# A two-layer diffusion backbone on eight cores: a convolution pass on ScalarE, and the front of attention beside the down projection

## The edit

Four parts of the program are moved, and the arithmetic of the results stays.

- Start: the modulation tiles arrive in pairs (shift and scale of the same chunks), the coefficients are formed by pairs of chunks, and the normalised first half is written into eight buffers of its own, so it needs no modulation tile; the first matmul group waits chunk by chunk.
- Recurrent block: ScalarE does the first scaling of the convolution (with its bias) from PSUM, VectorE the taps; both first inputs are projected before the first gates and the gelu projections after them; gelus run two at a time in odd rounds; the product of gate and input is formed before the square root is there.
- Attention's front: during the down projection of the second half, key/value tiles 0 to 3 and query tiles 0 and 1 are projected, two products of them after each of four down chunks, with their squares, norm and rotary, and the keys are turned. The keys of the second half come between the first items of the scores, normed by pairs of tiles. Squares of four query heads are one ScalarE pass and one VectorE reduction where there were four passes with an accumulating read; key squares move from GpSimd to ScalarE.
- Buffers: attention borrows 4 of the weight slots where it borrowed 7, and the down weights and the projection weights are planned into fixed parts of the slots. The wait for freed output banks is taken bank by bank.

```diff
+                    xn0 = [sb(f"xn0_{i}", [128, H], F32, es) for i in range(DC)]
...
+        FIRST_MODS = [0, 4, 1, 5, 2, 6, 3, 7]
+        for i, m in enumerate(FIRST_MODS):
+            plan(("mod", m), (0, -1, i))
...
+                plan(("dn", f, do), (st, 2, do),
+                     range(NUNIT) if f != 2 else range(NUNIT - 4) if do < 4 else range(NUNIT - 4, NUNIT))
...
+        GATES_AT_LRU = [[0, 1], [3], [2], [5], [4], [7], [6], []]
+        for dc in range(2):
+            plan(("wix", dc), (1, -1))
         for dc in range(DC):
-            if dc + 1 < DC:
+            if 2 <= dc + 1 < DC:
                 plan(("wix", dc + 1), (1, dc))
             for m in range(MOD_AT_LRU[dc], MOD_AT_LRU[dc + 1]):
                 plan(("mod", m), (1, dc))
-            if dc + 3 < DC:
-                plan(("wig", dc + 3), (1, dc))
+            for n_ in GATES_AT_LRU[dc]:
+                plan(("wig", n_), (1, dc))
...
-        lend(NUNIT - 7, "att tiles", (4, 8))
-        for n_ in range(6):
-            plan(("wq", n_), (4, 5 if n_ < 4 else 1))
+        for n_ in (4, 5, 0, 1, 2, 3):
+            plan(("wq", n_), (4, 5 if n_ < 4 else 1), range(NUNIT - 4))
+        lend(NUNIT - 4, "att tiles", (4, 8))
...
+                        if f == 0 and k == 0 and g == 0:
+                            PE.wait_ge(h_at[s], dc + 1)
...
+                    lag = 2 if f == 2 and tt == 1 else 1
+                    if do >= lag:
+                        pe_sumsq(s + 1, tt, do - lag)
+                    elif do == 0 and tt > 0:
                         pe_sumsq(s + 1, 0, 7)
                     if tt == 0:
                         for m in mods_down(f, do):
                             pe_mod(m)
-                    if f == 2 and tt == 1 and 2 <= do < 4:
-                        pe_ckT(do - 2)
+                    if f == 2 and tt == 1:
+                        pe_front(do)
...
             inproj(0, 0)
-            for dc in (0, 2, 1):
-                inproj(dc, 1)
+            inproj(1, 0)
             for dc in range(DC):
                 gates(dc)
-                if dc + 1 < DC:
+                if 2 <= dc + 1 < DC:
                     inproj(dc + 1, 0)
                 pe_mods(MOD_AT_LRU[dc], MOD_AT_LRU[dc + 1], 4)
-                if dc + 3 < DC:
-                    inproj(dc + 3, 1)
+                for n_ in GATES_AT_LRU[dc]:
+                    inproj(n_, 1)
...
+        def pe_front(do):
+            if do == 1:
+                pe_ckT(0)
+                pe_ckT(1)
+            elif do == 2:
+                pe_kv(0)
+                pe_kv(1)
+            elif do == 3:
+                pe_kv(2)
+                pe_kv(3)
+            elif do == 4:
+                pe_q(0, 0)
+                pe_q(0, 1)
+            elif do == 5:
+                pe_q(1, 0)
+                pe_q(1, 1)
+            elif do == 6:
+                pe_turn_k(0)
+            elif do == 7:
+                pe_turn_q(0)
...
+            pe_sumsq(s, 1, 6)
             pe_sumsq(s, 1, 7)
-            q_half(1, 0)
-            q_half(1, 1)
+            pe_turn_q(1)
             banks.skip.clear()
-            for tc in range(4):
-                kv(tc)
-            turn_q(0)
-            for tc in range(4, 8):
-                kv(tc)
-            turn_q(1)
-            between = {(0, 2): lambda: turn_k(0), (0, 6): lambda: turn_k(1),
-                       (0, 8): lambda: q_half(2, 0, 7), (0, 10): lambda: q_half(2, 1, 7),
-                       (1, 2): lambda: turn_o(0), (1, 3): lambda: turn_q(2, 7),
-                       (1, 4): lambda: q_half(3, 0, 7), (1, 6): lambda: q_half(3, 1, 7),
-                       (1, 10): lambda: turn_q(3, 7)}
+            between = {(0, 2): lambda: pe_kv(4, 7), (0, 3): lambda: pe_kv(5, 7),
+                       (0, 4): lambda: pe_kv(6, 7), (0, 5): lambda: pe_kv(7, 7), (0, 6): lambda: pe_turn_k(1, 7),
+                       (0, 7): lambda: pe_q(2, 0, 7), (0, 9): lambda: pe_q(2, 1, 7),
+                       (1, 2): lambda: turn_o(0), (1, 3): lambda: pe_turn_q(2, 7),
+                       (1, 4): lambda: pe_q(3, 0, 7), (1, 6): lambda: pe_q(3, 1, 7),
+                       (1, 10): lambda: pe_turn_q(3, 7)}
             for G in range(2, 6):
-                between[G, 0] = lambda G=G: q_half(G + 2, 0, 7)
+                between[G, 0] = lambda G=G: pe_q(G + 2, 0, 7)
                 between[G, 2] = lambda G=G: turn_o(G - 1)
-                between[G, 4] = lambda G=G: q_half(G + 2, 1, 7)
-                between[G, 10] = lambda G=G: turn_q(G + 2, 7)
+                between[G, 4] = lambda G=G: pe_q(G + 2, 1, 7)
+                between[G, 10] = lambda G=G: pe_turn_q(G + 2, 7)
...
+            o_freed = [None] * 3
             def pv(i):
                 G, kc = i // KC, i % KC
                 g = G % 2
                 if kc == 0:
                     for bo in range(3):
                         b, n, freed = banks.take(("o", G, bo), freed=(o_at, 3 * G + bo + 1), fixed=4 + bo, counts=bo < 2)
-                        if freed:
-                            PE.wait_ge(*freed)
+                        o_freed[bo] = freed
                 PE.wait_ge(p_at, i + 1)
                 if i == 0:
                     PE.wait_ge(v_ones, 1)
                     PE.wait_ge(cv_in, 32)
                 if G == 0 and kc >= 4:
-                    PE.wait_ge(kvraw_at, 2 * (kc - 3))
+                    PE.wait_ge(kvraw_at, 3 * (kc - 3))
                 for a in range(8):
+                    if kc == 0 and a % 3 == 0 and o_freed[a // 3]:
+                        PE.wait_ge(*o_freed[a // 3])
...
+                if s == N_ATT:
+                    act_front(dc)
+            act_rstd(s, 1)
...
-            gelu(0)
+            def conv_own(dc):
+                p, s_full, n = pair(("x", dc))
+                ACT.wait_ge(s_full, n)
+                if dc >= 2:
+                    ACT.wait_ge(lru_at, LRU_STEP * (dc - 2) + 1)
+                ACT.activation(out=xc[dc % 2][:], in_=p[:], func=AF.Identity, bias=convb_sb[:, dc:dc + 1],
+                               scale=convw_sb[:, 1, dc:dc + 1]).then_inc(c0_at, 1)
+            conv_own(0)
+            conv_own(1)
             for dc in range(DC):
                 k = dc % 2
-                for n_ in range(dc + 1, min(dc + 3, DC)) if dc % 2 == 0 else ():
+                for n_ in (dc - 1, dc) if dc % 2 == 1 else ():
...
+                if 2 <= dc + 1 < DC:
+                    conv_own(dc + 1)
...
+        def act_q(tc, hf):
+            i = tc * 2 + hf
+            p, s_full, n = whole(("q", tc, hf))
+            ACT.wait_ge(s_full, n)
+            ACT.wait_ge(qred_at, i)
+            ACT.activation(out=qsq[:], in_=p[:].rearrange("p (a d) -> p a d", a=4), func=AF.Square).then_inc(qsq_at, 1)
+        def act_q_rstd(tc, hf):
+            i = tc * 2 + hf
+            S = ssqq[tc % 2][:, hf * 4:hf * 4 + 4]
+            ACT.wait_ge(qred_at, i + 1)
+            ACT.activation(out=S, in_=S, func=AF.Ln, bias=eps_sb[:, 0:1], scale=1.0 / HD).then_inc(qrs_at, 1)
+            ACT.wait_ge(qrs_at, 2 * i + 1)
+            ACT.activation(out=S, in_=S, func=AF.Exp, scale=-0.5).then_inc(qrs_at, 1)
+        def act_kv(tc):
+            p, s_full, n = whole(("kv", tc))
+            ACT.wait_ge(s_full, n)
+            if tc == 4:
+                ACT.wait_ge(kssq_at, 2)
+                ACT.wait_ge(rope_at, 20)
+            ACT.activation(out=kvst[tc // 4][:, tc % 4, :], in_=p[:], func=AF.Copy).then_inc(kvraw_at, 1)
+            ACT.activation(out=Vt[:, 4 + tc, :, 0:HD], in_=p[:, 256:512].rearrange("p (g d) -> p g d", g=NKV),
+                           func=AF.Copy).then_inc(kvraw_at, 1)
+            ACT.activation(out=ksq[:, tc % 4, :], in_=p[:, 0:256], func=AF.Square).then_inc(kvraw_at, 1)
+        def act_k_rstd(p):
+            S = ssqk[:, p * 4:(p + 1) * 4]
+            ACT.wait_ge(kssq_at, p + 1)
+            ACT.activation(out=S, in_=S, func=AF.Ln, bias=eps_sb[:, 0:1], scale=1.0 / HD).then_inc(krs_at, 1)
+            ACT.wait_ge(krs_at, 2 * p + 1)
+            ACT.activation(out=S, in_=S, func=AF.Exp, scale=-0.5).then_inc(krs_at, 1)
+        def act_front(do):
+            if do == 2:
+                act_kv(0)
+                act_kv(1)
+                act_k_rstd(0)
+            elif do == 3:
+                act_kv(2)
+                act_kv(3)
+                act_k_rstd(1)
+            elif do == 4:
+                act_q(0, 0)
+                act_q_rstd(0, 0)
+            elif do == 5:
+                act_q(0, 1)
+                act_q_rstd(0, 1)
+                act_q(1, 0)
+                act_q_rstd(1, 0)
+            elif do == 6:
+                act_q(1, 1)
+                act_q_rstd(1, 1)
...
+            exps(0, 1)
             for dc in range(DC):
                 act_apply(s, 1, dc)
-            for tc in range(4):
-                kv(tc)
-            k_rstd(0)
+            exps(1, 4)
             for tc in range(4, 8):
-                kv(tc)
-            k_rstd(1)
```

(170 more changed lines are left out.)

338 lines of the change are left out of this document (122 added, 216 removed).

## The computation

```python
def sub_in(x, g, m, sidx):
    shift, scale = m[:, sidx, 0], m[:, sidx, 1]
    return rmsnorm(x, g[sidx]) * (1 + scale[:, None, :]) + shift[:, None, :]
def swiglu(h, w_gu, w_down):
    gt, up = jnp.split(h @ w_gu, 2, axis=-1)
    return (jax.nn.silu(gt) * up) @ w_down
# recurrent block: four taps, two gates per direction, two scans, gelu branch
xb, yb = jnp.split(xn @ w_in, 2, axis=-1)
xc = centred_dwconv(xb, conv_w, conv_b)
log_a = LRU_C * r * jax.nn.log_sigmoid(lam)       # r, i: sigmoids of gate matmuls of xc
a = jnp.exp(log_a)
u = jnp.sqrt(-jnp.expm1(2.0 * log_a)) * (i * xc)
y = (hf + hb) * jax.nn.gelu(yb)                   # hf, hb: scans forward and backward
# attention
q, k, v = qkv_heads(xn, w_qkv, q_g, k_g)          # q and k RMS-normalised by head
qs, ks_ = apply_axial_rope(qs, cos, sin), apply_axial_rope(ks_, cos, sin)
o = softmax(q k^T / sqrt(128)) v                  # 512 cached keys + 1,024 own
```

## Where the time went without the edit

| | |
|---|---|
| median of 3 | 1533.17 us |
| the profiled execution's own time, its span | 1533.53 us, 1532.5 us (cores 1524.6 to 1532.5) |
| PE busy (TensorE) | 1324.9 us, 86% |
| ACT busy (ScalarE) | 548.2 us, 36% |
| DVE busy (VectorE) | 531.5 us, 35% |
| chain that ended last | PE 70%, DVE 13%, ACT 9%, issue 4%, DMA 3% |
| stages, from the span's start | start to 56.5, first FFN to 300, recurrent block to 520, two FFNs to 1013, attention to 1271, last FFN to the end |

### Profiler output for the unedited kernel

How to read it: one execution, slowest core, us unless ns; L and a number is a source line. 1 busy time by engine, 2 the same in 40 slices (tenths; PEclk the granted TensorE clock), 3 DMA queues, 4 the chain that set the end, 5 groups by cost and what they waited for, 6 DMA issues and landing times.

```text
span 1532.5 us, 21414 instructions; the slowest of 8 cores (1524.6 to 1532.5 us)
## 1 busy us (share of the span) xinstructions
PE 1324.9 (86%) x7702; PEld 653.8 (43%) x7702; DVE 531.5 (35%) x860; ACT 548.2 (36%) x798; POOL 125.1 (8%) x237
## 2 busy tenths in 40 slices
PE   4699999776757899999999999886677889999996
PEld 2344444322223344444445444354455544444444
DVE  2411212239997421111222211335333453111123
ACT  4511112358874521112231121335566664111112
POOL 1111100011111000000001110001000010000000
PEclk9799999977767899999999999997889999999998
DMA  8997850127888665530549994123000319553002
GB/s 191 172 173 134 140 84 14 28 43 119 137 131 135 108 110 94 100 68 14 97 69 151 167 167 80 21 42 83 1 1 1 56 23 144 98 107 57 1 13 98
DMA packets 41662, 133.14 MB, mean 87 GB/s; under 512 B 7704, under 2 KB 10960, under 8 KB 41432
## 3 DMA queue, kind: packets, MB, share of 16 engines
q0 software_dynamic: 33168, 119.81, 47.1%
q1 hardware_dynamic: 7664, 11.73, 2.3%
q10 hardware_dynamic: 728, 0.23, 0.1%
HBM read 245.22 MB, written 6.32 MB: 164 GB/s over the span
## 4 chain that ended last, share of the span: by engine, by line
PE 70%; DVE 13%; ACT 9%; issue 4%; DMA 3%; DVEq 0%; ACTq 0%; POOL 0%; SPq 0%; POOLq 0%
PE pss L507 37%; PE pss L539 17%; ACT s_hT L953 3%; PE pss L862 3%; PE pss L840 2%; PE pss L716 2%; DVE s_xc L1329 2%; DMA s_unit<-mod_w 2%; DVE s_xn L1220 2%; PE pss L784 2%; ACT s_qj L1057 1%; ACT s_PT L1091 1%; PE pss L597 1%; DVE s_tm L1342 1%; PE pss L484 1%
## 5 line engine op out<-in xcount | busy, mean ns | idle before, releaser
L507 PE MATMUL pss<-s_hT,s_unit 128*128 128x512 bf16 x2816 | 619.8, 382 | 15.2 <-ACT s_hT L953 15.2
L507 PEld LDWEIGHTS pss<-s_hT,s_unit 128*128 128x128 bf16 x2816 | 275.2, 98 | 347.6 <-issue 25.5
L539 PE MATMUL pss<-s_act,s_unit 128*128 128x512 bf16 x1408 | 316.1, 381 | 0.0
L1286 DVE TENSOR_TENSOR s_act<-s_sg,pss 128x512 bf16<-128x512 f32 x176 | 120.7, 687 | 475.0 <-PE pss L507 438.2
L992 ACT ACTIVATE s_sg<-pss 128x512 f32<-128x512 f32 x176 | 104.5, 595 | 456.1 <-PE pss L507 456.0
L539 PEld LDWEIGHTS pss<-s_act,s_unit 128*128 128x128 bf16 x1408 | 138.0, 98 | 165.5 <-issue 2.9
L935 ACT ACTIVATE s_sq<-s_xT 128x512 bf16<-128x512 f32 x104 | 63.9, 627 | 310.0 <-DVE s_xT L1237 302.2
L1237 DVE SCALAR_TENSOR_TENSOR s_xT<-pss,s_coefg,s_xT 128x512 f32<-128x512 f32 x96 | 71.0, 749 | 272.3 <-PE pss L539 241.1
L1091 ACT ACTIVATE s_PT<-pss,s_maskb 128x1024 bf16<-128x1024 f32 x96 | 103.7, 1112 | 49.0 <-PE pss L840 48.6
L862 PE MATMUL pss<-s_Vt,s_PT 128*128 128x129 bf16 x768 | 67.3, 238 | 42.1 <-ACT s_PT L1091 33.3
L953 ACT ACTIVATE s_hT<-s_xn,s_coef 128x512 bf16<-128x512 f32 x96 | 72.8, 805 | 46.1 <-DVE s_xn L1220 46.1
(11 more groups left out here) (151 smaller groups left out, 834.5 us busy)
## 6 DMA issues: line engine op xcount, KB each, us to landing
s_unit<-ffn_w_gu POOLq DMA_DIRECT2D x88, 512.0 KB, 8.9
s_unit<-mod_w POOLq DMA_DIRECT2D x72, 512.0 KB, 9.6
s_unit<-ffn_w_down POOLq DMA_DIRECT2D x32, 704.0 KB, 6.9
s_xtok<-xin SPq DMA_DIRECT2D x8, 512.0 KB, 11.1
s_unit<-lru_w_in POOLq DMA_DIRECT2D x16, 256.0 KB, 9.3
y<-s_ytok SPq DMA_DIRECT2D x8, 512.0 KB, 2.6
s_unit<-att_w_qkv POOLq DMA_DIRECT2D x6, 512.0 KB, 5.0
s_unit<-lru_w_out POOLq DMA_DIRECT2D x4, 512.0 KB, 14.0
```

Of the source, the lines that this page charges most:

```text
L507: mm = PE.matmul(ps[b][:], sv[:, dc, g, :], hT[:, dc, half(tt)], start=(dc == 0), stop=(dc == DC - 1))
L539: mm = PE.matmul(ps[b][:], sv[:, fc, :], act[tt][:, fc, :], start=(fc == 0), stop=(fc == FC - 1))
L1286: DVE.tensor_tensor(out=act[tt][:, j, :], in0=sg[k % 4][:], in1=p[:], op=ALU.mult).then_inc(prod_at[f], 1)
```

## Measured

The edit saved 1.4% of the run time.

| | before | after |
|---|---|---|
| median | 1533.17 us at first, 1536.89 us of the four executions set beside the changed kernel (1532.5 to 1704.09) | 1514.15 us (1513.6 to 1517.01) |
| ratio (1704.09 and 1517.01 us left out) | | 0.986, 95% interval 0.9824 to 0.9896 |
| spans of the cores, profiled execution | 1524.6 to 1532.5 us | 1486.0 to 1512.7 us |

The first measurement is within 2% of the kernel before, the second is faster by over 2%.

A forecast was written before the change was run, and what follows sets the result against it. TensorE was taken to bound the FFNs, the change acting where TensorE waits. The terms 6 + 11 + 17 + 1 = 35 us less gave 1498 us, shaded to 1500 for new ScalarE waits; range 1485 to 1516.

The forecast's parts named there:

- 6 us at the start: Before the first FFN: with normalised chunks ready, only the last pair's coefficients and two ScalarE passes remain, about 6 us less.
- 11 us in the recurrent block: Recurrent block: first gates some 8 us sooner, 0 to 0.4 us per round, 2 us from the early product; sum 11 us.
- 18 us in attention: Attention: third group about 17 us earlier through projections moved into the down pass, plus 1 us counted from later groups.
- the front: Attention's start: some 15 us of projections move into the down pass, hiding VectorE's work; third group about 17 us earlier.
- its keys would stall the first group: Attention's first group: the second half's norm still costs about 9 us, and its keys stall the group once more.
- 1 to 3 us from the later groups: Later attention groups: ScalarE saves accumulating reads but must wait for VectorE's reduction; 1 to 3 us less.
- I give the rounds only 0 to 0.4 us each: Recurrent rounds: 1.3 us leaves VectorE, about 1.1 us joins ScalarE, the two meet; gain 0 to 0.4 us a round.
- the strongest way to the other side: In-order ScalarE and VectorE delay the down pass and alternate in recurrent rounds: 1.5 us a round, 25 in attention; 1537 us.
- the row at 344.4 us: Recurrent block of the kernel before: the timeline row at which the prediction said the first scans began.

The follow-up runs named there:

- the second: The changed kernel measured again, unaltered, against the kernel before: 1497.13 and 1499.3 us in two of four executions, ratio 0.9766.

## Afterwards

### Why the predicted time held, and which terms of the sum were wrong

The prediction gave 1500 us (1485 to 1516) as a sum of 6 us at the start, 11 us in the recurrent block and 18 us in attention. The changed kernel measured 1514.15 us, 1.4% less than before, and 1497.13 and 1499.3 us, 2.3% less, in executions in which no core was held at 0.81 of TensorE's clock. The range held both. The prediction thought a gain of over 2% the likeliest (0.56); the first measurement stayed within 2%, the second passed it. The total was right for the second, but by luck: by stages of the slowest core the start gave 5 us (6 forecast), the recurrent block 1 (11) and attention 30 (18), so two terms were wrong by much and cancelled.

**Main cause of the gain: attention, 30 to 35 us.** With the start and the recurrent block put back and attention changed alone the kernel took 1499.12 and 1500.18 us, against 1532.84 to 1535.57 us before: 35 of the 36 us that the whole change gave in the same set. It has two parts. One is the front, that is the projections of the first tiles moved beside the down projection (13.8 us by the stages, the first two groups of scores included); the other is the later attention groups, of which groups 2 to 5 give 15.9 us. What the prediction said of the front was sound: projections, squares, norm and rotary of the first tiles hide in the down pass, where TensorE is busy 97 of 101.4 us, and the third group begins 13.8 us earlier counted from the start of the down pass (predicted: 17). It said that the norm of the second half would still be paid and that its keys would stall the first group, and the trace has waits of TensorE of 5.3 us for the exponential behind the norm and 6.6 us for the normed keys.

**The term that failed low: "1 to 3 us from the later groups".** Groups 2 to 5 went from 95.4 to 79.5 us. The prediction weighed ScalarE's passes (fewer accumulating reads, one wait for VectorE) and took no account of the one number that changed in the order of its work: two exponentials are now issued ahead of the squares of each query half, where it was one. With only that put back the groups took 98.1 us and the kernel 1512.22 us, 14 us more than the changed kernel without cores at 0.81. Before, TensorE came back from a query projection to an exponential that stood behind the squares, and the mean granted clock in these groups was 0.91, now 0.98. The window of the groups and the wait for exponentials (us in total, times, longest) in the kernel before:

```profile
1117.00:1212.40 95.40, 72.45 (x673) 50.50 (x672) 34.57 (x67) 65.37 (x121) 2.12 (x4) 0.91 0.11 20
PE pss L862 <- ACT s_PT L1091: 18.8, 13, 3.1
```

In the changed kernel that wait is 8.1 us. With the lead put back, a stop of 2.08 us was followed by 3.6 us at a granted clock of 0.53, that is mostly at the level of 1.2 GHz, where it had been 1.00 (two matmuls took 1.06 us after it, and 0.59 us before it), so that stop cost more than its own length. Putting back the four accumulating squares alone gave 1507.53 us, so they had a share of about 9 us, more of it ahead of the third group than in these. The two do not add up: with the lead as before, the groups took 98.1 us with the single pass and 95.4 us without it, in the kernel before; with the longer lead they took 79.4 us with it and 83.8 us without it. So the single pass helped these groups only together with the longer lead.

**The term that failed high: 11 us in the recurrent block.** The first scans do begin 9.2 us earlier, counted from the first FFN. But from there to the output projection the stage takes 126.8 us where it took 121.7 us, and on the slowest core the output projection and norm lose 3 us more (0.4 to 1.6 us on the others; the cause is open); 1 us is left there, and with this block alone changed the ratio was 0.9999 (0.9988 to 1.001). The median core keeps 3 us of it from the first to the second FFN, but the time is that of the slowest. The failing step was "I give the rounds only 0 to 0.4 us each": the busy sums (now 107 us of ScalarE, 106 us of VectorE in 126.8) do meet, as was said, but the taps of the convolution, which stay on VectorE, wait for a scaling that stands behind the tanhs and exponentials in ScalarE's order, and in the rounds with gelus those stand behind the gelus. The changed kernel's VectorE, from the first scans to the output projection, waits:

```profile
DVE s_xc L1418 <- ACT s_xc L1064: 13.0, 6, 4.4
```

For the same stretch before, the list of waits names none of VectorE for ScalarE. The windows of the stretch (VectorE's busy time is the third of the pairs), before and changed:

```profile
349.20:470.90 121.70, 77.31 (x628) 33.11 (x626) 113.70 (x109) 100.27 (x81) 19.11 (x36) 0.72 0.81 132
334.90:461.70 126.80, 88.15 (x665) 37.08 (x666) 106.10 (x102) 107.12 (x88) 18.78 (x36) 0.75 0.80 125
```

VectorE lost 7.6 us of work and got 13.0 us of waits. This is the case of ScalarE and VectorE each waiting for the other, which the prediction named as the strongest way to the other side, in this stage only and at 0.7 us a round where it had 1.5. One reading was off as well: the row at 344.4 us that the prediction takes for the first scans is the product ahead of them; they began at 349.2.

**The start** was right within 1 us on the stage (the first FFN begins 5.1 us earlier), though what ends last is now the arrival of the weights on one core and the last chunks' scaling on ScalarE on another. On the whole time it shows less: with the start put back alone the kernel took 1499.95 us (1497.71 to 1503.2), 1 to 3 us more than with it.

**Main cause of the smaller gain in the first measurement (1514.15 us):** on two to four cores TensorE ran at a lower clock. In the profiled execution it was 0.81 from 483 to 645 us on cores 0, 1, 4 and 5, and the gate phase of the second FFN took them 176 us against 156.6 us on the others, which ended 16 to 27 us sooner. The prediction had no term for it. It is not shown that the change brings it: the same kernel ran without it in two of four later executions, the kernel with the recurrent block alone changed had it once in the first FFN, and the kernel before had cores at a lower mean clock in 7 of 27 executions measured beside the experiments. Nor is it shown that the change has no part in it. Why it came in every execution of the first set and only in some of the others stays open; the later sets ran on different chips, and the chip was not tested apart.

### What to carry to other kernels

When engines hand work to each other in order, count how many finished items the consumer has in hand at the moment the producer turns to something else: one more item ahead, at no cost in work, gave 14 of 36 us here. Moving a pass from a full engine to a less busy one can give nothing if the pass lands in the middle of the chain that feeds the next round, as it did here; compare the length of the loop, not only the two busy sums. And where cores of one execution differ by more than they ever did, read each core's granted clock before explaining the difference by the kernel.

### What the runs showed of the hardware

- A granted clock of 0.81 for some 160 us with TensorE busy nearly throughout: about 161 us on cores 0, 1, 4 and 5 of the changed kernel, from the recurrent block's output projection into the second FFN (TensorE busy 156 of 162 us on core 5), and 158.3 us on cores 2 and 3 in the first FFN of the kernel with the recurrent block alone changed (busy 158 of 158 us). It cost about 20 us in the first case and 28 us in the second. The Trainium skill, "TensorE: Matmul & The Clock Gate", section "Seeing it yourself", describes a peak-current limit at 13/16 of the clock once three cores of a die run dense matmuls. The level agrees (0.81). The rest does not: in both profiles pairs of cores were slowed, in the first of them two of each die, while their neighbours kept 1.00 under the same load (core 2 of the changed kernel from 540 to 660 us, busy throughout), and the profile before has all eight cores in dense matmuls (busy 353 to 355 of 360 us from 540 to 900) with none at 0.81. In one execution that was timed without a trace, 1517.01 us, it was the four cores of one die that had the lower mean clock.
- A table load of ScalarE takes 1.28 us, as the Trainium skill states in "ScalarE: Activation LUTs", section "What ACT_TABLE_LOAD costs" (1283 ns). The same section adds a drain of about 1380 ns, 2.66 us in all; this trace does not show it. On core 5 of the changed kernel the next activation starts 0.01 us after the load:

```profile
326.61 1.28 ACT L1097 ACT_TABLE_LOAD   x1
327.90 2.00 ACT L1097 ACTIVATE s_tm<-s_tm,s_qh 128x2048 f32<-128x2048 f32 x1
```
